# The final norm of a hybrid transformer layer: weights applied on GpSimd and turned between the last down products, the root per token put in at the eviction

**Profile.** One profiled execution on the slowest core, in us unless ns is written; L12 is line 12 of the kernel. 1 busy time (PEld: TensorE's weight loads), 2 busy tenths in 40 slices (PEclk: granted clock), 3 DMA queues, 4 the chain that ended last, 5 costly groups with the idle time before them and its releaser, 6 DMA issues. The chain is left out here.

```text
span 3186.1 us, 45902 instructions
## 1 busy us (share of the span) xinstructions
PE 3094.1 (97%) x17038; PEld 2641.3 (83%) x17038; DVE 2191.7 (69%) x2991; ACT 1261.0 (40%) x1691; POOL 164.3 (5%) x186
## 2 busy tenths in 40 slices
PE   6999999999999999999989999999998999999997
PEld 3368888888888888888869999999997888888886
DVE  6786676766767676774477667776656666777667
ACT  5652122221222222222247777753344444444443
POOL 3200000000000000000000033320000000000000
PEclk8999999999999999999989999999999999999999
DMA  8766454554648667573325554455454655566663
GB/s 306 249 195 187 156 188 142 171 160 141 200 126 277 200 224 255 175 265 93 99 75 170 166 164 147 147 177 159 146 166 152 187 186 187 181 185 188 185 187 110
DMA packets 438918, 563.31 MB, mean 177 GB/s; under 512 B 17855, under 2 KB 395064, under 8 KB 437896
## 3 DMA queue, kind: packets, MB, share of 16 engines
q1 hardware_dynamic: 432208, 545.80, 54.1%
q0 software_dynamic: 2816, 9.43, 0.9%
q10 hardware_dynamic: 3768, 6.37, 0.6%
HBM read 553.14 MB, written 8.39 MB: 176 GB/s over the span
## 5 line engine op out<-in xcount | busy, mean ns | idle before, releaser
L389 ACT ACTIVATE w_hi<-raw 128x1024 fp32r<-128x1024 f32 x736 | 776.8, 1059 | 1473.6 <-PE bank L406 1146.3
L394 DVE TENSOR_TENSOR w_lo<-raw,w_hi 128x1024 fp32r<-128x1024 f32 x736 | 910.9, 1240 | 640.2 <-ACT w_hi L389 639.1
L404 PE MATMUL bank<-h_hi,w_hi 128*128 128x512 f32 x1472 | 575.4, 391 | 1.2 <-issue 1.0
L405 PE MATMUL bank<-h_lo,w_hi 128*128 128x512 f32 x1472 | 574.2, 390 | 0.0
L406 PE MATMUL bank<-h_hi,w_lo 128*128 128x512 f32 x1472 | 574.1, 390 | 0.0
L410 PE MATMUL bank<-h,w_hi 128*128 128x512 f32 x1472 | 523.4, 400 | 14.4 <-DVE x_res L893 6.8
L411 PE MATMUL bank<-h,w_lo 128*128 128x256 f32 x1472 | 414.2, 281 | 0.0
L620 DVE SCALAR_TENSOR_TENSOR states<-ada_raw,silu_c,states 128x1024 f32<-128x1024 f32 x300 | 375.6, 1280 | 2.3
L410 PEld LDWEIGHTS bank<-h,w_hi 128*128 128x128 f32 x1472 | 277.6, 189 | 86.2 <-issue 10.0
L404 PEld LDWEIGHTS bank<-h_hi,w_hi 128*128 128x128 f32 x1472 | 277.4, 188 | 60.5 <-issue 2.7
L405 PEld LDWEIGHTS bank<-h_lo,w_hi 128*128 128x128 f32 x1472 | 277.4, 188 | 57.9 <-issue 0.2
(11 more groups left out here) (288 smaller groups left out, 4163.1 us busy)
## 6 DMA issues: line engine op xcount, KB each, us to landing
raw<-in_ffn_w_dram SPq DMA_DIRECT2D x528, 512.0 KB, 3.6
ada_raw<-in_ada_w_dram SPq DMA_DIRECT2D x256, 512.0 KB, 4.5
raw<-in_w_in_dram SPq DMA_DIRECT2D x176, 512.0 KB, 3.8
raw<-in_ada_w_dram SPq DMA_DIRECT2D x32, 512.0 KB, 4.9
raw<-in_w_out_dram SPq DMA_DIRECT2D x32, 512.0 KB, 3.5
spec<-spec_spill POOLq DMA_DIRECT2D x8, 768.0 KB, 4.9
spec_spill<-spec_out ACTq DMA_DIRECT2D x4, 1280.0 KB, 6.6
xin<-in_x_dram SPq DMA_DIRECT2D x1, 2048.0 KB, 15.0
```

Of the source, the lines that this page charges most:

```text
L389: nc.scalar.activation(w_hi[un.slot(j)][:], raw[un.slot(j)][:], ACT.Copy).then_inc(hi_done, 1)
L394: nc.vector.tensor_tensor(w_lo[un.slot(j)][:], raw[un.slot(j)][:], w_hi[un.slot(j)][:].bitcast(F32), ALU.subtract).then_inc(lo_done, 1)
L404: nc.tensor.matmul(o, w_hi[slot][:, c0:c0 + P], hi, start=start, stop=False, skip_group_check=True)
L405: nc.tensor.matmul(o, w_hi[slot][:, c0:c0 + P], lo, start=False, stop=False, skip_group_check=True)
```

**Old kernel.**

| what | before |
|---|---|
| time, median of three runs | 3180.53 us |
| the profiled execution's own time | 3187.91 us |
| its span in the profile | 3186.1 us |
| TensorE busy | 3094.1 us, 97% |
| VectorE busy | 2191.7 us, 69% |
| ScalarE busy | 1261.0 us, 40% |
| GpSimd busy | 164.3 us, 5% |
| first matmul of the last 8 down units | at 3139.05 us |
| first output transfer issued | at 3178.05 us |

**Reference program.**

```python
def _rmsnorm(x, g):
    xf = x.astype(F32)
    y = xf * lax.rsqrt(jnp.mean(xf * xf, axis=-1, keepdims=True) + EPS)
    return (y * g.astype(F32)).astype(x.dtype)

def _swiglu(h, w1, w3, w2):
    return (jax.nn.silu(h @ w1) * (h @ w3)) @ w2
...
    x = x + 0.5 * mx[8] * _swiglu(_modulate(_rmsnorm(x, norm_ffn2[l]), mx[6], mx[7]),
                                  ffn2_w1[l], ffn2_w3[l], ffn2_w2[l])
return _rmsnorm(x, final_norm)
```

**Modification.** In the last 8 down units each product is made in three matmuls of 256 columns into one half of a bank, so that VectorE adds once per block. The squares go through four buffers, two blocks behind, and their sums four blocks behind. GpSimd multiplies each finished block of `x_res` by the norm's weights; TensorE turns four blocks at a time after the down units 3, 5 and 7, and the last four after the sums. The first two groups are copied out for the left half of the tokens by ScalarE. The mean is made per token as a column (128 x 2), with the table of the root loaded early; root and reciprocal work on 128 x 2. The reciprocal is the scale of the eviction (or of a second pass in place), on ScalarE for tokens 0 to 127 and on VectorE for tokens 128 to 255. The output goes in 8 transfers of 256 KB. Three small semaphores early in the kernel are merged into one.

```diff
-                        for n in range(2):
+                        for n in range(1 if sums else 2):
                             if n:
                                 ve.wait_ge(s["badd"], c * KB + (d + 1))
                             ins = nc.vector.scalar_tensor_tensor(
@@
-                        if ntok == 512:
-                            last = three_pass(o, un.slot(j), c0, g_hi[f][:], g_lo[f][:], f == 0, f == FBLK - 1)
+                        if ntok == 512 or single:
+                            last = three_pass(o[:, 0:ntok], un.slot(j), c0, g_hi[f][:], g_lo[f][:], f == 0, f == FBLK - 1)
@@ sync
+                for a, done in enumerate((fin["left"], fin["right"])):
+                    sy.wait_ge(done, q + (1 if a else 5))
+                    sy.dma_start(out[0][a * P:(a + 1) * P, q * 512:(q + 1) * 512], xt[:, a, q * 512:(q + 1) * 512]).then_inc(fin["dma"], 16)
@@ gpsimd
+            for kb in range(KB):
+                po.wait_ge(fb_["bfree"], KB * N_CHUNK + kb + 1)
+                nc.gpsimd.tensor_scalar(xo[:, kb, :], x_res[:, kb, :], cols[1][:, 64 + kb:65 + kb], None, ALU.mult).then_inc(fin["o"], 1)
@@ tensor
+            def turn_out(q):
+                pe.wait_ge(fin["o"], 4 * q + 4)
+                for a in range(TB):
+                    if q >= 2:
+                        pe.wait_ge(fin["left"], 2 * (q - 2) + a + 1)
+                    for k in range(4):
+                        ins = nc.tensor.transpose(bank[q % 2 * 2 + a][:, k * P:(k + 1) * P], xo[:, 4 * q + k, a * P:(a + 1) * P], ident[:])
+                    ins.then_inc(fin["tr"], 1)
+            ffn_pe(..., ending=lambda j: j in TURN_OUT_AT and turn_out(TURN_OUT_AT.index(j)))
+            pe.wait_ge(nf["sum"], KB - 2)
+            for n, part in enumerate((sq_sum, last_sq(KB - 2), last_sq(KB - 1))):
+                if n:
+                    pe.wait_ge(nf["sq"], KB - 2 + n)
+                for a in range(TB):
+                    ins = nc.tensor.matmul(bank[4][:, a:a + 1], part[:, a * P:(a + 1) * P], one_col, start=(n == 0 and a == 0), stop=(n == 2),
+                                           skip_group_check=True)
+            ins.then_inc(nf["mean"], 1)
+            turn_out(3)
@@ scalar
+            def ending2(j):
+                if j == 0:
+                    nc.scalar.activation(root[:, 0:2], ones_d[:, 0:2], ACT.Sqrt)
+                else:
+                    square_last(2 * j - 2)
+                    square_last(2 * j - 1)
+                if j in (4, 6):
+                    for a in range(TB):
+                        ac.wait_ge(fin["tr"], j - 4 + a + 1)
+                        nc.scalar.activation(last_part((j - 4) // 2, a), bank[j - 4 + a][:], ACT.Copy).then_inc(fin["left"], 1)
...
+            nc.scalar.activation(root[:, 0:2], bank[4][:, 0:2], ACT.Sqrt, scale=1.0 / D, bias=EPS).then_inc(nf["root"], 1)
+            ac.wait_ge(nf["rstd"], 1)
+            ac.wait_ge(fin["left"], 4)
+            for q in range(4):
+                if q >= 2:
+                    ac.wait_ge(fin["tr"], 2 * q + 1)
+                nc.scalar.activation(last_part(q, 0), last_part(q, 0) if q < 2 else bank[q % 2 * 2][:], ACT.Copy,
+                                     scale=rstd[:, 0:1]).then_inc(fin["left"], 1)
@@ vector
+            def sums2(d):
+                if 4 <= d < 14:
+                    sum_last(d - 4)
+                if d == 13:
+                    for kb in range(10, KB - 2):
+                        sum_last(kb)
...
+            nc.vector.reciprocal(rstd[:, 0:2], root[:, 0:2]).then_inc(nf["rstd"], 1)
             ve.wait_ge(nf["rstd"], 1)
-            for kb in range(KB):
-                nc.vector.scalar_tensor_tensor(out=xo[:, kb, :], in0=x_res[:, kb, :], scalar=cols[1][:, 64 + kb:65 + kb],
-                                               in1=rstd[:, 0:256], op0=ALU.mult, op1=ALU.mult).then_inc(fin["o"], 1)
+            for q in range(4):
+                part = xt[:, 1, q * 512:(q + 1) * 512]
+                if q < 2:
+                    ve.wait_ge(fin["left"], 2 * q + 2)
+                else:
+                    ve.wait_ge(fin["tr"], 2 * q + 2)
+                nc.vector.tensor_scalar(part, part if q < 2 else bank[q % 2 * 2 + 1][:], rstd[:, 1:2], None, ALU.mult).then_inc(fin["right"], 1)
```

More of the change, by code:

```diff
@@ L321, in build @@
         cols_done = sem("cols_done")
-        silu_done = sem("silu_done")
+        small_act = sem("small_act")
         tr_done = sem("tr_done")
         tr_out = sem("tr_out")
-        lb_act = sem("lb_act")
         lb_dve = sem("lb_dve")
@@ L366, in build @@
         ms = chain_sems("wout", ("hi", "lo", "done"))
-        fin = chain_sems("fin", ("o", "tr", "ev", "dma"))
+        fin = chain_sems("fin", ("o", "tr", "left", "right", "dma"))
         def load_unit(sy, un, j, src):
@@ L431, in col_unit, with last_sq @@
             last.then_inc(w_used, 1)
+        def last_sq(kb):
+            return sq2[:, kb % 4 * SEQ:(kb % 4 + 1) * SEQ]
         def square_block(ac, s, src, kb):
@@ L703, in build, with ffn_pe @@
         SUB_FIRST, SUB_LOOP = (6, 7, 11, 15), (3, 7, 11, 15)
-        def ffn_pe(pe, s, base, hi, lo, parts, last_parts, ntok, loops, split, between=None):
+        def ffn_pe(pe, s, base, hi, lo, parts, last_parts, ntok, loops, split, between=None, ending=None):
             downs = DOWN[ntok]
@@ L721, in up, with down @@
                     both_unit(pe, un, j, kg, [out(2 * part), out(2 * part + 1)], hi, lo)
-            def down(un, j, jj, c, g_parts):
+            def down(un, j, jj, c, g_parts, single=False):
                 g_hi, g_lo = g_parts
@@ L772, in ffn_pe, with ffn_act @@
                     ada_spread(pe)
-                down(un, j, j, N_CHUNK - 1, last_parts)
-        def ffn_act(ac, s, base, g, g_hi, last_hi, ntok, loops, norm, res, early):
+                down(un, j, j, N_CHUNK - 1, last_parts, True)
+                if ending:
+                    ending(j)
+        def ffn_act(ac, s, base, g, g_hi, last_hi, ntok, loops, early, ending):
             def silu(un, j, sub, c):
@@ L832, in ffn_act, with ffn_dve @@
                     round_unit(ac, un, j + AHEAD)
[L833 to L837, removed]
+                ending(j)
+        def ffn_dve(ve, s, base, g, parts, last_parts, ntok, res, gt, loops, early, sums):
             ve.sem_inc(s["bfree"], KB)
@@ L869, in glo, with add @@
                     nc.vector.tensor_tensor(g_lo[b][:], g[b], g_hi[b][:].bitcast(F32), ALU.subtract).then_inc(s["glo"], 1)
-            def add(un, j, jj, c, norm=None):
+            def add(un, j, jj, c, sums=None):
                 if jj == 0:
@@ L895, in add @@
                                 scalar=gate[:, gt, d, 0:1], in1=res[0][:, d, :], op0=ALU.mult, op1=ALU.add)
-                            if n == 0:
+                            if n == 0 and not sums:
                                 ins.then_inc(s["badd"], 1)
                     ins.then_inc(s["bfree"], 1)
-                    if norm and d:
-                        sum_block(ve, norm, d - 1, ntok)
+                    if sums:
+                        sums(d)
             def step(un, j, at, c):
@@ L943, in ffn_dve @@
                     rest_unit(ve, un, j + AHEAD)
-                add(un, j, j, N_CHUNK - 1, norm)
+                add(un, j, j, N_CHUNK - 1, sums)
                 if j == 3 and ntok == 512:
                     ada_gather(ve)
-            sum_block(ve, norm, KB - 1, ntok)
         def as_rows(ap, n):
@@ L1034, in _ @@
             for q in range(4):
[L1035 to L1038, removed]
+                for a, done in enumerate((fin["left"], fin["right"])):
+                    sy.wait_ge(done, q + (1 if a else 5))
+                    sy.dma_start(out[0][a * P:(a + 1) * P, q * 512:(q + 1) * 512], xt[:, a, q * 512:(q + 1) * 512]).then_inc(fin["dma"], 16)
+            sy.wait_ge(fin["dma"], 16 * 8)
         def halves(ap, m):
@@ L1122, in spec_step @@
             return q if r == 0 and 0 <= q < 4 else None
+        TURN_OUT_AT = (3, 5, 7)
         @block.tensor
@@ L1449, in _ @@
             ins.then_inc(n2["mean"], 1)
[L1450 to L1454, removed]
-                pe.wait_ge(fin["o"], 4 * q + 4)
[L1456 to L1460, removed]
+            def turn_out(q):
+                pe.wait_ge(fin["o"], 4 * q + 4)
+                for a in range(TB):
[4 more added lines that the diff above has]
+                    ins.then_inc(fin["tr"], 1)
+            ffn_pe(pe, fb_, U_FFN2, lambda k: h2[:, k, 0, :], lambda k: h2[:, k], (g2_hi, g2_both), g2_last, 256, F2_LOOPS,
+                   n2["lo"], ending=lambda j: j in TURN_OUT_AT and turn_out(TURN_OUT_AT.index(j)))
+            pe.wait_ge(nf["sum"], KB - 2)
[7 more added lines that the diff above has]
+            turn_out(3)
         @block.scalar
@@ L1474, in _ @@
             nc.scalar.activation(silu_c[:, :, 0], cols[3][:, 0:16], ACT.Silu)
-            nc.scalar.activation(silu_c[:, :, 1], cols[3][:, 16:32], ACT.Silu).then_inc(silu_done, 1)
```

(62 more changed lines are left out.)

**Outcome.** New time over old: 0.996, so close to no change.

Over 20 runs each, the changed kernel took 3169.94 us and the kernel before 3182.16 us (medians). The ratio is 0.996, with a 95% interval of 0.9947 to 0.9973: about 12.7 us less, between 8.6 and 16.9 us. The prediction was 3168 us.

What follows compares the result with a forecast made beforehand. TensorE was taken to bound the kernel up to the last 8 down units, then waits for VectorE and one-by-one handoffs. Units 2.9 us earlier, first transfer near 3166.6 and 7 us of output gave 12.6 us less: 3168 us, range 3160 to 3177.

Steps and rivals of the forecast that it cites:

- The mechanism: Last 8 down units: TensorE waits up to 1.81 us for VectorE; one add per block and lagging sums take VectorE off the path.
- The sum: Down units ending 2.9 us earlier, first transfer near 3166.6, 7 us of output: end near 3173.5, 12.6 us earlier.
- its three other terms: Last 8 down units about 23 us plus 1.7 us of transposes; tail to first transfer 2.7 us; output 7 us.
- The start of the down units: Last 8 down units: taken to run from 3139.05 to 3166.74 us before, and to end near 3163.9, 2.9 us earlier.
- The pace of TensorE without waits: Last 8 down units: 2.84 us a unit without waits, about 23 us for eight, plus 1.7 us for two groups of transposes.
- The gap behind the last product: From last product to first output transfer: about 2.7 us instead of 11.3 us, so the first transfer leaves near 3166.6.
- The output: From first transfer to end: 2 MB at 323 GB/s makes 6.5 us; 7 us kept of the 8.05 before.
- GpSimd: Blocks in the last down units: off the path if each costs about 0.82 us, since one comes every 1.45 us.
- The way to a slower kernel: GpSimd at 2.7 us a block beside busy VectorE: 16 blocks end near 3185, time about 3185 us; slower: 0.03.
- The early turns: Between the last down units: two groups of 8 transposes at 0.1 us each, 1.7 us in all on TensorE.

**Why the prediction was right, and where it was wrong.**

The main cause of the 12.7 us is that VectorE and ScalarE no longer hold up the last 8 down units. With the new down units and the tail of the kernel before, the stretch from the first matmul of these units to the end took 40.7 us instead of 50.1: 9.3 of the 13.9 us that the whole change takes off it (50.1 to 36.2). TensorE's four waits for an added block, 6.8 us together in the kernel before, are gone. The other parts follow from three kernels: the new tail, with products and turns that don't wait for the root, the root and its reciprocal for two columns instead of 256, the factor put in at the eviction on two engines and 8 transfers for 4, brought 5.0 us (40.7 to 35.7, with products and turns all behind the last product); making the products early on GpSimd brought another 1.1 us (35.7 to 34.6); turning between the down units cost 1.6 us (34.6 to 36.2). The old down units with the new tail were not run. But from the end of VectorE's last add to the end of the span the old tail took 16.6 us behind the old down units and 16.5 us behind the new ones, and the new tail 9.9 to 10.6 us behind three kinds of down units (10.1 us in the changed kernel). By that the two parts hardly touch each other.

The mechanism was forecast rightly: TensorE waited for VectorE's adds, and one add per block with sums that lag takes VectorE off its path. How the gain divides was forecast wrongly.

- The time. Forecast 3168 us in 3160 to 3177, measured 3169.94 us. The forecast of no more than 0.5% agrees too: the ratio is 0.996 (the interval, 0.9947 to 0.9973, reaches just beyond 0.5%). The sum forecast 12.6 us less; the median moved by 12.2 us. That it came so close is luck: the sum left out a gain of 3.0 us at the start, and its three other terms were together 1.8 us too short.
- The start of the down units. This is the step that failed. The prediction took TensorE's first matmul of the last 8 down units to be at 3139.05 us. That is the second unit; the first begins at 3136.04 us. So it set 27.7 us, the time of seven units, against the 23 us that it gave to eight new ones, and a gain of 2.9 us came out. The eight took 30.7 us before and 25.1 us after, 5.6 us less. Behind the last product it forecast 9.7 us less, and 8.3 us were measured. Another 2.0 us of those belong to the down units too: VectorE's last add came 2.8 us behind the last product before, and 0.9 us behind it with the new down units and the old tail. So the prediction placed most of the gain in the tail, and most of it lay in the down units.
- The pace of TensorE without waits. Forecast 23 us for eight units and 1.7 us for two groups of turns at 0.1 us a transpose; measured 23.4 us in a kernel without early turns and 25.1 us with them. The three matmuls of 256 columns cost 0.36 us a step, the two of 512 and 256 0.35 us. (The 2.84 us that it read for a unit is not what its row gives: 5.79 us for two units make 2.90 each, and 2.90 is what its end at 3163.9 us rests on.)
- The gap behind the last product. Forecast 2.7 us, measured 3.3 us. The six tiny products are twelve instructions of TensorE, and the last eight alone fill 1.05 us (3158.79 to 3159.84 us).
- The output. Forecast 7 us, measured 7.8 us. At 378 GB/s the 2.1 MB take 5.5 us; the other 2.2 us are start and landing. The 323 GB/s that the forecast used as the bound were measured with the DMA engines 0.87 busy, and so were not their limit; the start and landing that it added, 0.5 us, were too little. The assumption that the output bounds the end was right: doing the turns late changed it by nothing (7.77 us in both). The Trainium skill, Perfetto Trace Analysis, section Roofline, says that a core that has the memory to itself can exceed its share of 358 GB/s and is bounded by its 16 DMA engines at about 435 GB/s; the trace agrees that the share can be exceeded. It had its engines fully busy at 378 GB/s already, and no run here reached 435.
- GpSimd. Forecast 0.82 us a block and off the path; it took 0.92 to 1.99 us, and the first seven blocks, made while VectorE had no idle time, took 9.67 us. It stayed off the path: TensorE waited 0.4 us for it, once, ahead of the last group of turns, which the first transfers don't need. The way to a slower kernel, 2.7 us a block, did not come; no row had shown that price, and the slowest single block stayed under 2 us.
- The early turns. The prediction booked their 1.7 us as a cost and never asked what they bring. They bring 0.1 us: with all 32 turns behind the mean the stretch took 34.6 us instead of 36.2. They cost that much only because TensorE no longer waits. With squares and sums put back to their old places and the single add kept, TensorE waited again, the turns stood inside its waits, and the last product ended only 1.1 us later than in the changed kernel.

**What to carry to other kernels.**

Ahead of a change at the end of a kernel, find the first thing that streams at a rate of its own to the end (here 2 MB of output in 7.8 us): work that can follow its start need not be moved ahead of the last product, and moved there it costs full price wherever that engine sets the pace. Where the engine waits anyway, such work can hide in its waits. When engines wait for each other in turn, as rounding for squares, squares for adds, adds for low parts, measure the period of the circle and cut either the load or the coupling; the gains of the two overlapped here. Find the start of a stretch by the tile that its first instruction reads, and count its units, before its waits are added up. And read a rate as a bound only where the share of busy time beside it is full.

**What the runs showed of the hardware.**

GpSimd and VectorE slowed each other. The views by tile of the products and the timeline of VectorE, both of the changed kernel:

```profile
L1112 POOL TENSOR_SCALAR xo<-x_res,cols x16: 917/986/1993, 3138.0 to 3159.3; 128x256 f32<-128x256 f32 x16
```

```profile
3140.25 1.21 DVE L393 TENSOR_TENSOR w_lo<-raw,w_hi 128x1024 fp32r<-128x1024 f32 x1
...
3142.77 1.34 DVE L393 TENSOR_TENSOR w_lo<-raw,w_hi 128x1024 fp32r<-128x1024 f32 x1
...
3148.65 0.65 DVE L2238 TENSOR_TENSOR sq_sum<-sq_sum,sq 128x256 f32<-128x256 f32 x1
```

A product took 0.92 us at the least and 1.99 us at the most; a low part took up to 1.34 us instead of 1.21, a sum up to 0.65 us instead of 0.42. Two kernels that turn all blocks behind the mean differ only in where the products are made, and show that GpSimd is the cause: with the products on GpSimd the low parts of this stretch took up to 1.35 us and the sums up to 0.52 us; with none on GpSimd no low part took more than 1.23 us and no sum more than 0.43 us. It cost nothing on the path, as the last product ended at 23.39 us in both. The Trainium skill, SBUF — State Buffer, section SBUF: two separate sides, has GpSimd and VectorE share a pair of ports as an exclusive lock, which VectorE needs, among others, for operations with two inputs in SBUF when GpSimd reads SBUF too. The traces agree in this, that the operations seen to stretch are of that kind. The same product on VectorE took 0.29 us, with one input and a scalar per partition.

The granted clock fell where TensorE idled. At the end of the kernel before TensorE stood still from 3166.75 us but for the two matmuls of the mean at 3170.49; the granted clock was 1.00 (2.4 GHz) up to 3170 us, 0.70 in the mean from 3170 to 3172, and 0.50 (1.2 GHz) behind, where a transpose took 0.20 us. At 1.00, in the changed kernel, it took 0.11 us (eight from 3157.55 us, right behind the last product, the next matmul at 3158.42). So an early turn costs half of what a turn cost at the end of the kernel before. That is not because it is early: with all 32 behind the mean of the new tail, ahead of which TensorE stood still for under 0.3 us at a time, the clock was 1.00 and they took 3.69 us, 0.12 us each.
